# Queries and keys of the retention layer: four plain products replaced by two Strassen cycles

## What was changed

The queries and keys of a pair of heads (256 columns each) were two tiles of 96 matmuls. Now they are one Strassen cycle of seven block products of 24 matmuls: the rows of the 2x2 weight block are the halves of the features, its columns the queries and the keys. The sums of h that the scheme needs (seven adds and four low parts on 128x1280 elements) are made by DVE before the value tiles are multiplied out, the sums of weights (four a cycle, 128x1024) by DVE, three of the seven low parts a cycle by DVE and four by POOL; the partial results are copied out by ACT and added by DVE. Both cycles run in one stretch ahead of all eight natural tiles, the convolution's steps are dealt out anew, and the tile of the retention's results gets another layout.

```diff
+H_DVE = (T2, T1, T4)
+NATURAL = [T_HEADS + 6 * i_ + b_ for i_ in range(2) for b_ in range(2, 6)]
...
+    if t_ == T_HEADS:
+        for s_ in range(2):
+            BLOCKS += [("h", s_, i_) for i_ in range(7)]
+            RAW_SEQ += [("h", s_, i_) for i_ in (B11, T1, B22, B21)]
+    if T_HEADS <= t_ < T_WR and t_ not in NATURAL:
+        continue
...
+        def head_source(s, i):
+
+            if i in (T2, T3):
+                rows = (qk_first, qk_second)[s][:].rearrange("p e r n -> p (e r) n")
+                return rows[:, :, 0:256] if i == T2 else rows[:, :, HALF:HALF + 256]
+            return raw(("h", s, B21 if i == T4 else i)).rearrange("p (k n) -> p k n", n=256)
...
+            def head_block(s, i):
+
+                row, col = {B11: (0, 0), T1: (0, 1), B22: (1, 1), B21: (1, 0)}[i]
+                c0 = 1024 + 512 * col + 256 * s
+                load_raw(("h", s, i), even_w_in[0, 512 * row:512 * (row + 1), c0:c0 + 256].rearrange("(k p) n -> p k n", p=P))
...
+            for i in (B11, T1):
+                head_block(0, i)
             load_ada(2)
+            head_block(0, B22)
             load_ada(3)
-
-            for i in range(2):
-                for b in range(6):
-                    col = (1024 + 256 * i, 1536 + 256 * i, 2048 + 512 * i, 3072 + 512 * i,
-                           2304 + 512 * i, 3328 + 512 * i)[b]
-                    load_tile(T_HEADS + 6 * i + b, k8(even_w_in[0], col))
-                    load_ada(M_HEADS + 6 * i + b)
-                    if b in (2, 5):
-                        head = 2 * i + (b == 5)
-
-                        sp.wait_ge(acc_full, G_HEADS + G_PAIR * i + (17 if b == 5 else -1))
-                        for r in range(2):
-                            sp.dma_start(S[:, r, 3 * r, :], state_ret[0, 0, r, bass.ds(head, 1)]
-                                         .rearrange("a d e -> (a d) e")).then_inc(s0_in, 16)
+            head_block(0, B21)
+            load_ada(4)
+            for i in (B11, T1, B22):
+                head_block(1, i)
+            load_ada(5)
+            head_block(1, B21)
+            load_ada(6)
+            for j, t in enumerate(NATURAL):
+                i, b = divmod(t - T_HEADS, 6)
+                col = (2048 + 512 * i, 3072 + 512 * i, 2304 + 512 * i, 3328 + 512 * i)[b - 2]
+                load_tile(t, k8(even_w_in[0], col))
+                if j == 0:
+                    load_ada(M_HEADS - 1)
+                load_ada(M_HEADS + j)
+                if b in (2, 5):
+                    head = 2 * i + (b == 5)
+                    if head == 0:
+                        wait_low(sp, "h", 1, B22)
+                        wait_low(sp, "h", 1, T4)
...
+            def head_strassen(s):
+
+                H1, H2, H3, H4 = (lambda k, i=i: [h_sum_hi[i][:, k, :], h_sum_lo[i][:, k, :]] for i in (1, 2, 3, 4))
+
+                def one(i, operand, bank, m, opens=True):
+                    block_product(("h", s, i), 256, 4, bank, m, operand, opens)
+
+                wait_low(pe, "h", s, B11)
+                for m in range(2):
+                    if s == 0:
+                        pe.wait_ge(act_free, 8)
+                    else:
+                        pe.wait_ge(h_last, 1 + m)
+                    one(B11, A11, 6 + m, m)
+                wait_low(pe, "h", s, T2)
+                pe.wait_ge(h_sum_ready, 1)
+                for m in range(2):
+                    pe.wait_ge(h1_done, 2 * s + 1 + m)
+                    one(T2, H2, 6 + m, m, False)
+                wait_low(pe, "h", s, T3)
+                pe.wait_ge(h_sum_ready, 2)
+                for m in range(2):
+                    pe.wait_ge(h2_done, 2 * s + 1 + m)
+                    one(T3, H3, 6 + m, m, False)
+                strips((4, 6)[s])
+                wait_low(pe, "h", s, T1)
+                pe.wait_ge(h_sum_ready, 3)
+                for m in range(2):
+                    if s == 0:
+                        pe.wait_ge(dve_free, V_VAL + 5 + m)
+                    else:
+                        pe.wait_ge(h_out, 3 + m)
+                    one(T1, H1, m, m)
+                wait_low(pe, "h", s, B22)
+                pe.wait_ge(h_sum_ready, 4)
+                for m in range(2):
+                    pe.wait_ge(h_out, 6 * s + 1 + m)
+                    one(B22, H4, m, m, False)
+                strips((5, 7)[s])
+                wait_low(pe, "h", s, B21)
+                for m in range(2):
+                    if s:
+                        pe.wait_ge(h_out, 5 + m)
+                    elif m == 0:
+                        pe.wait_ge(dve_free, V_VAL + 7)
+                    one(B21, A12, (2, 5)[m], m)
+                wait_low(pe, "h", s, T4)
+                for m in range(2):
+                    pe.wait_ge(h3_done, 2 * s + 1 + m)
+                    one(T4, A22, 6 + m, m, False)
+
+            for s in range(2):
+                head_strassen(s)
...
+            for j, t in enumerate(NATURAL):
+                i, b = divmod(t - T_HEADS, 6)
+                e = (b - 2) // 2
+                hooks = ada_hooks(M_HEADS + j)
+
+                def free(n, at=NT * j):
+                    if at + n < 4:
+                        pe.wait_ge(h_out, 12)
...
+            def head_partials(s, out, groups, done):
+
+                for m in range(2):
+                    act.wait_ge(acc_full, G_H + 14 * s + groups + m)
+                    nc.scalar.activation(out[:, m, :], ps[:, 6 + m, 0:HALF], ACT.Copy).then_inc(done, 1)
+
+            def head_cycle(s):
+
+                g = G_H + 14 * s
+                if s:
+                    act.wait_ge(h_out, 6 * s)
+                head_partials(s, head1, 1, h1_done)
+                head_split(s, T1, g)
+                head_split(s, B22, g + 2)
+                head_partials(s, head2, 3, h2_done)
+                head_split(s, B21, g + 4)
+                head_partials(s, (qk_first, qk_second)[s][:, :, 1, HALF:], 5, h3_done)
+                head_split(s, T4, g + 6)
+                if s == 0:
+                    head_split(1, B11, g + 8)
+                    head_split(1, T2, g + 10)
+                    head_split(1, T3, g + 12)
+                else:
+                    split(NATURAL[0], g + 8, (0,))
+                    split(NATURAL[0], g + 10, (1,))
+                wait_low(act, "h", s, T3)
+                for m in range(2):
+                    act.wait_ge(acc_full, g + 13 + m)
+                    nc.scalar.activation((qk_first, qk_second)[s][:, m, 0, HALF:], ps[:, 6 + m, 0:HALF],
+                                         ACT.Copy).then_inc(h_last, 1)
...
+            h_sum_split(2, 6)
+            h_sum_split(3, 5)
+            h_sum_split(1, 4)
+            h_sum_split(4, 8)
+            head_split(0, B11, G_VAL + 4)
+            head_split(0, T2, G_VAL + 4)
+            head_split(0, T3, G_H)
+            head_cycle(0)
...
+            def h_sum_low(i, count):
+
+                dve.wait_ge(h_split_done, count)
+                nc.vector.tensor_tensor(h_sum_lo[i][:], h_raw[i][:], h_sum_hi[i][:].bitcast(F32),
+                                        ALU.subtract).then_inc(h_sum_ready, 1)
+
+            def head_lo(s, i):
+
+                key = ("h", s, i)
+                wHs, wLs = weights(key, 256)
+                dve.wait_ge(wh_done, BLOCK_AT[key] + 1)
+                nc.vector.tensor_tensor(wLs, head_source(s, i), wHs.bitcast(F32), ALU.subtract).then_inc(hw_low, 1)
+
+            def head_add(s, i):
+
+                b11, b12, b22, b21, t2, t3 = (head_source(s, n) for n in (B11, T1, B22, T4, T2, T3))
+                if i == T3:
+                    wait_raw(dve, "h", s, T1)
+                    wait_raw(dve, "h", s, B22)
+                    out, a, b, op = t3, b22, b12, ALU.subtract
+                elif i == T2:
+                    wait_raw(dve, "h", s, B11)
+                    dve.wait_ge(hw_sum, 4 * s + 1)
+                    out, a, b, op = t2, t3, b11, ALU.add
+                elif i == T1:
+                    out, a, b, op = b12, b12, b11, ALU.subtract
+                else:
+                    wait_low(dve, "h", s, B21)
+                    out, a, b, op = b21, b21, t2, ALU.subtract
+                nc.vector.tensor_tensor(out, a, b, op).then_inc(hw_sum, 1)
+
+            def head_out(s, b, m):
+
+                bank, done = ((m, h3_done), (m, h2_done), ((2, 5)[m], h1_done))[b]
+                dve.wait_ge(acc_full, G_H + 14 * s + 7 + 2 * b + m)
+                dve.wait_ge(done, 2 * s + 1 + m)
+                out = (qk_first, qk_second)[s][:, m, 1 if b < 2 else 0, HALF:] if b == 0 else \
+                    (qk_first, qk_second)[s][:, m, 1 if b < 2 else 0, 0:HALF]
+                add = out if b == 0 else (head2, head1)[b - 1][:, m, :]
+                nc.vector.tensor_tensor(out, ps[:, bank, 0:HALF], add, ALU.add).then_inc(h_out, 1)
...
+            h_add(h_raw[2][:], *first_h(0, 0))
+            h_add(h_raw[3][:], *first_h(0, 1))
+            h_add(h_raw[1][:], *first_h(4, 1))
```

(231 more changed lines are left out.)

134 lines of the change are left out of this document (49 added, 85 removed).

## The computation

```python
h = rmsnorm(x, norm_g[layer, 0]) * (1 + sc1) + sh1
u_val, u_gate, q, k, v, g = jnp.split(h @ w_in, idx, axis=-1)      # q, k: 512 columns each
conv_out = conformer_conv(u_val, u_gate, w_dw, b_dw, ln_g, ln_b)   # depthwise, width 31
qf = q.reshape(B, L, RET_HEADS, RET_DK).astype(jnp.float32) * (RET_DK ** -0.5)
kf = k.reshape(B, L, RET_HEADS, RET_DK).astype(jnp.float32)
vf = v.reshape(B, L, RET_HEADS, RET_DV).astype(jnp.float32)
o, s_fin = bi_retention(qf, kf, vf, log_gamma, s0.astype(jnp.float32))
ret_out = (jax.nn.silu(g.astype(jnp.float32)) * layernorm_f32(o).reshape(B, L, -1)).astype(h.dtype)
y = jnp.concatenate([conv_out, ret_out], axis=-1) @ w_out
```

## Where the time went without the edit

| what | value |
|---|---|
| time, median of 3 runs | 1533.13 us (1532.93 to 1533.91) |
| the profiled execution's own time | 1531.19 us |
| its span | 1529.3 us |
| TensorE matmuls busy | 1499.2 us (98% of the span) |
| TensorE weight loads busy | 1462.3 us (96%) |
| DVE busy | 1208.6 us (79%) |
| ACT busy | 708.8 us (46%) |
| POOL busy | 604.0 us (39%) |
| granted TensorE clock over the span | 0.998 |

### Profiler output for the unedited kernel

One profiled execution on the slowest core, in us unless ns is written; L12 is line 12 of the kernel. 1 busy time (PEld: TensorE's weight loads), 2 busy tenths in 40 slices (PEclk: granted clock), 3 DMA queues, 4 the chain that ended last, 5 costly groups with the idle time before them and its releaser, 6 DMA issues. The chain is left out here.

```text
span 1529.3 us, 28267 instructions
## 1 busy us (share of the span) xinstructions
PE 1499.2 (98%) x11658; PEld 1462.3 (96%) x11658; DVE 1208.6 (79%) x1925; ACT 708.8 (46%) x1162; POOL 604.0 (39%) x390
## 2 busy tenths in 40 slices
PE   8999999999999999999999999999999999999998
PEld 7999999999999999999999999999999999999998
DVE  5348678666799987897897888773599999999995
ACT  5323333334444554455455534653454445545563
POOL 0233313314323755665564253101322475447531
PEclk9999999999999999999999999999999999999999
DMA  9455334213233435433445121001222222322222
GB/s 327 162 175 170 98 95 168 74 44 117 90 126 111 139 125 180 135 127 125 139 138 164 36 84 63 29 1 56 73 66 70 83 70 77 103 83 70 84 83 83
DMA packets 121119, 162.18 MB, mean 106 GB/s; under 512 B 4640, under 2 KB 83488, under 8 KB 120992
## 3 DMA queue, kind: packets, MB, share of 16 engines
q1 hardware_dynamic: 119760, 159.34, 32.2%
q10 hardware_dynamic: 1232, 1.05, 0.2%
HBM read 156.44 MB, written 3.93 MB: 105 GB/s over the span
## 5 line engine op out<-in xcount | busy, mean ns | idle before, releaser
L2051 POOL TENSOR_TENSOR wL<-raw,wH 128x512 fp32r<-128x512 f32 x184 | 294.4, 1626 | 700.9 <-ACT wH L1475 484.4
L1180 PE MATMUL ps<-fx,wH 128*128 128x320 f32 x1344 | 297.5, 310 | 3.0 <-DVE held L2644 2.8
L1180 PEld LDWEIGHTS ps<-fx,wH 128*128 128x128 f32 x1344 | 224.1, 188 | 6.2 <-issue 5.9
L1180 PE MATMUL ps<-fx,wL 128*128 128x320 f32 x672 | 207.6, 309 | 0.0
L756 PE MATMUL ps<-hH,wH 128*128 128x320 f32 x576 | 181.4, 315 | 1.9 <-DVE hL L2137 1.3
L756 PE MATMUL ps<-hH,wL 128*128 128x320 f32 x576 | 178.0, 309 | 0.0
L756 PE MATMUL ps<-hL,wH 128*128 128x320 f32 x576 | 177.9, 309 | 0.0
L2051 POOL TENSOR_TENSOR wL<-raw_high,wH 128x512 fp32r<-128x512 f32 x92 | 130.5, 1445 | 95.7 <-ACT wH L1475 78.8
L756 PE MATMUL ps<-wH,hH 128*128 128x256 f32 x560 | 162.1, 289 | 2.4 <-DVE hL L2137 2.1
L756 PE MATMUL ps<-wL,hH 128*128 128x256 f32 x560 | 158.3, 283 | 0.0
L756 PE MATMUL ps<-wH,hL 128*128 128x256 f32 x560 | 158.3, 283 | 0.0
(11 more groups left out here) (305 smaller groups left out, 3853.5 us busy)
## 6 DMA issues: line engine op xcount, KB each, us to landing
ada<-in_ada_w SPq DMA_DIRECT2D x40, 1024.0 KB, 5.9
raw<-in_mlp_w SPq DMA_DIRECT2D x64, 512.0 KB, 3.7
raw_high<-in_mlp_w SPq DMA_DIRECT2D x64, 512.0 KB, 3.8
raw<-in_even_w_in SPq DMA_DIRECT2D x28, 512.0 KB, 5.8
pre_w<-in_ada_w SPq DMA_DIRECT2D x16, 512.0 KB, 9.2
raw<-in_odd_w_qkv SPq DMA_DIRECT2D x10, 512.0 KB, 3.7
raw<-in_even_w_out SPq DMA_DIRECT2D x8, 512.0 KB, 3.6
raw<-in_odd_w_o SPq DMA_DIRECT2D x6, 512.0 KB, 3.5
```

Source lines behind the costliest of these rows:

```text
L1180: last = nc.tensor.matmul(ps[:, bank, 0:HALF], a_, b_, start=(opens and k == 0 and p_ == 0), stop=(k == nk - 1 and p_ == 2), skip_group_ch ...
L2051: last = nc.gpsimd.tensor_tensor(wL[:, at % 4, cs], source(key)[:, cs], wH[:, at % 4, cs].bitcast(F32), ALU.subtract)
```

## Timing with the edit

Run time stayed within half a per cent, up by 0.32%.

The changed kernel takes 1536.11 us (median of 16 runs, 1534.44 to 1539.05); the kernel before took 1532.24 us beside it (16 runs, 1530.56 to 1534.22). The ratio is 1.0032, with a 95% interval from 1.0025 to 1.0038: slower by 3.9 us by the medians, and by 3.8 to 5.8 us by the interval. The spans differ by 6.8 us where the medians differ by 3.9 us.

What follows compares the result with a forecast made beforehand. TensorE was taken to set the end: -7.0 us of matmuls and +3 us of standing before the first natural tile left -4 us, with nothing for the sums of h; forecast 1529.0 us, range 1525.5 to 1534.5 us.

Steps and rivals of the forecast that it cites:

- saved matmuls: Queries and keys on TensorE: 384 matmuls of 320 columns become 336; the 48 that go save 7.0 us, all on the path.
- new waits: Before the first natural tile: TensorE stands for about 3 us, as DVE needs 56 us against TensorE's 53.4 us.
- The step that failed first: Sums of h before the value tiles: about 16 us on DVE, begun in its 10.92 us of idle time, counted as nothing.
- The second step: Two cycles: DVE's 34 convolution steps at 1.0 us and other work make 56 us, so TensorE waits about 3 us.
- The strongest way to the other side: Steps at 1.35 us throughout beside POOL; TensorE's wait grows to 15 us, kernel about 1541 us; slower by over 0.2%: 0.12.

## Review

### Why the prediction was wrong

The prediction counted 7.0 us of saved matmuls and 3 us of new waits, and forecast 1529.0 us; the kernel took 1536.11 us against 1532.24 us before, slower by 3.9 us.

**The saving was sized rightly.** 48 matmuls of 320 columns at 0.146 us are 7.0 us. With the sums of h made later and six of the twenty pairs of convolution steps moved out of the cycles, and nothing else altered in the change, the kernel took 1526.11 us against 1532.69 us before: 6.6 of the 7.0 us show.

**The step that failed first: the sums of h were counted as free.** The prediction put nothing in its sum for these seven adds and four low parts on DVE; by themselves they cost 5.5 us. It looked at two things, DVE's idle time of 10.92 us ahead of the value tiles and the banks that TensorE needs a tile later. It did not look at who else works at that time. From 56 to 66 us POOL makes the low parts of the value tiles, and TensorE starts on them at 60 us. DVE's sums, operations with both inputs in SBUF, and POOL's subtractions went nearly in turns: one POOL instruction, half a block, took 2.27 to 2.50 us instead of 1.26 us. TensorE waited 1.3 and 2.9 us for them, its clock fell to 1.2 GHz behind the second wait, and the value tiles took 6.8 us longer in the profiled execution. This is the main cause of the slowdown, and it needs nothing of the Strassen cycles: when the kernel before got the sums of h and nothing else, results unread, it went from 1532.69 to 1538.22 us, with the same two waits, 4.2 us in all. When the sums in the changed kernel were held until POOL had finished, the waits went back to 0.4 us and the kernel from 1536.11 to 1532.80 us. The trace of the kernel before had a sign of it: beside six convolution steps that took 1.35 us each instead of 0.82, POOL's halves from 97.25 us on took 1.75 us instead of 1.26. The prediction read the price of the steps there, and not POOL's.

**The second step, DVE's list in the cycles, was right in kind and too small.** The prediction had DVE short of time by 3 us, all of it in front of the first natural tile, from a convolution step of 1.0 us. The waits came to 5.8 us, and only 1.1 us stood at that tile. The other 4.7 us stood inside the two cycles, where TensorE needs a bank that DVE has to add out, because DVE does its work in a fixed order: before that add stood six steps that took 1.52 us each, most of the time beside POOL, against 0.83 us where POOL was idle. So the mean step was not the number that mattered, but the price of those steps that stand before an add that TensorE waits for. With 12 of the 40 steps moved behind the cycles these waits were 0, and the kernel took 1531.64 us, 4.5 us less than the changed kernel.

**The sum.** Taken together, -7.0 us for the matmuls, +5.5 us for the sums of h (in the kernel before, alone), and the waits for DVE, 5.8 us in the profiled execution, make +4.3 us; 3.9 us was measured. The same terms give -1.5 us with fewer steps in the cycles (1.05 us faster was measured), -6.7 us with the sums later and fewer steps together (6.6 us faster) and, with the 5.5 us of waits for DVE that were left there, -1.5 us with the sums later alone, where 0.1 us slower was measured: this last difference of 1.6 us is not accounted for. The strongest way to the other side that the prediction named, steps at 1.35 us all through and 15 us of wait at one tile, had the right partner, POOL, but the wrong place: it never considered what DVE does to POOL.

**What stays open.** How much of the loss is the clock and how much the waits is seen only in single executions. In that of the changed kernel, 3.8 of the 6.8 us at the value tiles are waits and 3.0 us are left for the clock; in that of the kernel with fewer convolution steps in the cycles, with the same waits, the clock's part was 1.3 us smaller. The runs of that kernel fall into two groups some 3 us apart, so the 4.5 us that the fewer steps gave are no firmer than that. When TensorE was given matmuls without use in the two waits at the value tiles, the clock stayed up there, but the time was 1535.82 us, as good as unchanged; in the execution that was profiled the clock fell in the first cycle instead, after a wait of 2.3 us.

### What to carry to other kernels

Work put into an engine's idle time was not free here, because it held back another engine that was making what the bottleneck needed next: look at the timeline of POOL under every gap of DVE that is to be filled, and price both sides, the operation and the one it holds back. Where an engine works down a fixed list, price the list from one wait of the bottleneck to the next, with durations taken from stretches with the same neighbours, not by its total. Here the order of the same work decided between 3.9 us slower and 6.6 us faster.

### What the runs showed of the hardware that was not expected

- DVE's operations with two SBUF inputs and POOL's subtractions went nearly in turns, at the cost of both: a sum of 128x1280 elements 1.41 us alone and 2.48 us beside POOL, a half of POOL's (128x512) 1.26 us alone and 2.27 to 2.50 us beside the sums; a convolution step 0.83 us alone and up to 1.90 us beside POOL, and POOL's halves beside the steps 1.90 us on average.
- The clock does not follow from the length of one wait. It fell to 1.2 GHz after two waits of 1.3 and 2.9 us close together at the value tiles, and, with the sums of h made later, after a single wait of 2.8 us in the first cycle (0.68 on average from 110 to 114 us). A wait of 2.3 us in the first cycle left it at 1.00 in the profiled execution of the changed kernel; with matmuls without use added at the value tiles, a wait of as long at the same place was followed by a stretch at 0.57.
- The same instructions met different clocks in different executions: in one the clock was at its upper level from the first gate matmul (22.5 us) on, in another it rose only at 28.7 us, and the last gate was done 2.0 us later.
